# Order of elements in the normalising write of q and k, hybrid gMLP and dilated-attention block, 8 cores

## What was changed

The `scalar_tensor_tensor` that multiplies the projection in PSUM, the gain of the channel and the factor `lr` visits the same elements in another order. Before, it went residue by residue: the output was written in runs of n/d consecutive elements, and both float32 sources were read with a step of d elements. Now it goes token by token: both sources are read in their order, and consecutive elements of the bfloat16 output lie a whole residue row apart (T/d elements in `qT`, 128 + T/d in `kT`), with the next position after every d of them. The access patterns are [n/d, d] in place of [d, n/d]. With dilation 1 the order of elements is the same as before. Waits, buffers and the number of instructions stay.

```diff
-                ve_.scalar_tensor_tensor(dst[:, :, j0:j0 + n // d], bank["q", nn][:, 0:n].rearrange("p (j r) -> p r j", r=d),
-                                         cf_t[:, gc:gc + 1], lr[nn % 3][:, 0:n].rearrange("p (j r) -> p r j", r=d),
+                ve_.scalar_tensor_tensor(dst[:, :, j0:j0 + n // d].rearrange("p r j -> p j r"),
+                                         bank["q", nn][:, 0:n].rearrange("p (j r) -> p j r", r=d),
+                                         cf_t[:, gc:gc + 1], lr[nn % 3][:, 0:n].rearrange("p (j r) -> p j r", r=d),
                                          ALU.mult, ALU.mult).then_inc(ve_qk, 1)
```

## What the kernel has to compute

```
def _dilated_mixture(qkv, qn_g, kn_g):           # patterns (128, 1), (512, 4), (2048, 16)
    for p, (window, dilation) in enumerate(B_PATTERNS):
        q = _rmsnorm(qkv[:, :, p, 0], qn_g[p])   # 8 heads of 64
        k = _rmsnorm(qkv[:, :, p, 1], kn_g[p])
        o, lse = _dilated_window(q, k, qkv[:, :, p, 2], window, dilation)
...
h = _rmsnorm(x, norm_g[l])
proj = jnp.einsum('bsd,dn->bsn', h, w_in[l])
ya = _gmlp_sgu(a_u, a_v, ...) * jax.nn.silu(a_gate)
ya = jnp.einsum('bsc,cd->bsd', ya, w_oa[l])
yb = jnp.einsum('bsc,cd->bsd', _dilated_mixture(...) * jax.nn.silu(b_gate), w_ob[l])
merged = jax.nn.sigmoid(g_a) * ya + jax.nn.sigmoid(g_b) * yb
x = x + jnp.einsum('bsd,de->bse', merged, w_out[l])
```

## The kernel as it stood

| | before |
|---|---|
| median of three runs | 1066.59 us (1064.22 to 1089.28) |
| profiled execution, its own time | 1063.73 us |
| span of its slowest core (cores 1055.4 to 1062.4) | 1062.4 us |
| PE, busy over the 1061.4 us span of the page | 940.7 us, 89% |
| DVE, busy | 602.3 us, 57% |
| ACT, busy | 526.5 us, 50% |
| L882, 120 instructions on DVE | from 35.4 to 584.0 us |
| granted TensorE clock, mean of a core | 0.961 to 0.965 of full speed |

### One profiled run, no edit

The page is one execution under the profiler, slowest core; times in us unless marked ns, Lnnn a source line. Parts: engine busy times, 40 slices in busy tenths (PEclk is TensorE's granted clock), DMA queues, the critical chain, the costliest instruction groups (busy, mean ns, idle before and its releaser), DMA issues.

```text
span 1061.4 us, 20199 instructions; the slowest of 8 cores (1055.4 to 1062.4 us)
## 1 busy us (share of the span) xinstructions
PE 940.7 (89%) x7154; PEld 538.5 (51%) x7264; DVE 602.3 (57%) x894; ACT 526.5 (50%) x946; POOL 162.0 (15%) x161
## 2 busy tenths in 40 slices
PE   2658769998799988999888979899999999999898
PEld 1336454664566645666455834444444444444343
DVE  7736795557676576765777776856553222222233
ACT  5655867657676576765777365643332121221100
POOL 2000000010000100000010000025454333332100
PEclk9789889999899998999989989999999999999999
DMA  9942521140330403303058000004455734550187
GB/s 244 215 105 58 119 72 11 11 38 5 31 31 1 40 2 31 31 3 31 2 68 83 22 1 1 1 1 40 41 55 73 77 36 41 49 51 1 65 300 269
DMA packets 101617, 62.53 MB, mean 59 GB/s; under 512 B 88720, under 2 KB 92816, under 8 KB 101520
## 3 DMA queue, kind: packets, MB, share of 16 engines
q0 software_dynamic: 91728, 26.61, 25.4%
q1 hardware_dynamic: 7344, 25.71, 7.0%
q10 hardware_dynamic: 2448, 8.91, 2.6%
HBM read 79.44 MB, written 8.39 MB: 83 GB/s over the span
## 4 chain that ended last, share of the span: by engine, by line
PE 68%; ACT 11%; DVE 7%; issue 7%; DMA 5%; ACTq 0%; POOL 0%; DVEq 0%; another core or an unknown queue 0%; POOLq 0%; SPq 0%
PE ps L559 50%; PE ps L611 12%; DMA wr<-w_in 4%; ACT lr L763 3%; PE ps L645 2%; PE ps L629 2%; ACT E L772 2%; ACT lr L765 2%; ACT sq L754 1%; DMA xt<-xh 1%; DVE hb L861 1%; ACT junk L743 1%; PE ps L594 1%; PE ps L577 1%; ACT ty L790 1%
## 5 line engine op out<-in xcount | busy, mean ns | idle before, releaser
L559 PE MATMUL ps<-hTo,wr 128*128 128x512 bf16 x1860 | 437.1, 385 | 17.7 <-DVE hTo L866 8.4
L559 PEld LDWEIGHTS ps<-hTo,wr 128*128 128x128 bf16 x1920 | 185.0, 99 | 227.8 <-issue 26.0
L1049 POOL DMA_DIRECT2D wr<-w_in x72 | 63.7, 894 | 497.5 <-PE ps L611 335.6
L754 ACT ACTIVATE sq<-ps 128x512 bf16<-128x512 f32 (+1 forms) x120 | 69.9, 585 | 119.2 <-PE ps L559 118.5
L772 ACT ACTIVATE E<-ps 128x512 bf16<-128x512 f32 x192 | 102.5, 589 | 38.7 <-PE ps L629 38.5
L611 PE MATMUL ps<-wr,hTo 128*128 128x128 bf16 x1536 | 114.9, 230 | 5.4 <-ACT E L772 3.8
L611 PEld LDWEIGHTS ps<-wr,hTo 128*128 128x128 bf16 x1536 | 104.3, 123 | 8.9 <-issue 5.9
L1011 DVE SCALAR_TENSOR_TENSOR m<-ta,ps 128x512 f32<-128x512 f32 x32 | 22.0, 688 | 145.7 <-PE ps L559 145.7
L907 DVE TENSOR_TENSOR E<-E,cbt 128x512 bf16<-128x512 bf16 x192 | 72.9, 422 | 26.5 <-ACT E L772 26.3
L763 ACT ACTIVATE lr<-ps,cft 128x512 f32<-128x512 f32 (+1 forms) x120 | 81.4, 678 | 6.0 <-remote 3.1
L765 ACT ACTIVATE lr<-lr 128x512 f32<-128x512 f32 (+1 forms) x120 | 74.5, 621 | 11.0
(11 more groups left out here) (87 smaller groups left out, 1094.7 us busy)
## 6 DMA issues: line engine op xcount, KB each, us to landing
wr<-w_in POOLq DMA_DIRECT2D x72, 256.0 KB, 6.1
xt<-xh SPq DMA_DIRECT2D x16, 512.0 KB, 3.7
xf<-xo ACTq DMA_DIRECT2D x16, 512.0 KB, 5.6
out<-ot SPq DMA_DIRECT2D x16, 512.0 KB, 5.5
xt<-xo SPq DMA_DIRECT2D x12, 512.0 KB, 9.6
xtx<-xo SPq DMA_DIRECT2D x4, 512.0 KB, 11.9
Wv<-w_in POOLq DMA_DIRECT2D x2, 1024.0 KB, 14.8
wr<-w_oa POOLq DMA_DIRECT2D x8, 256.0 KB, 6.7
```

The lines of the kernel that those rows point to most:

```text
L559: mm = tn.matmul(bank[:, 0:n], lhs(kc), rhs(kc), start=(kc == 0), stop=(kc == nk - 1))
L754: sc.activation(sq[nq % 4][:, 0:n], bank["q", nq][:, 0:n], AF.Square).then_inc(ac_sq, 1)
L1049: gp.dma_start(out=wr[n % NW][:, 0:4 if what == "ob" else 8, :], in_=src).then_inc(d_w[n % NW], 16)
```

## Forecast, written ahead of the run

TensorE was taken as the busiest engine in the attention stages, mostly covering VectorE. Cheap writes gave 7 us plus 2, about 9 us off; weighted with no change or a small loss, 4 us off: 1062 us, range 1052 to 1071.

## On the chip

The kernel now needs 4.1% more time.

The changed kernel took 1109.74 us (median of four runs, 1106.98 to 1111.19), against 1066.68 us; the ratio is 1.0413, interval 1.0386 to 1.0441. The forecast of 1062 us, 1052 to 1071, did not hold: the change costs about 43 us. The ratios and intervals leave out a few runs in a slower state of the chip, such as the 1089.28 us of the kernel before.

What follows compares the result with a forecast made beforehand.

Steps and rivals of the forecast that it cites:

- the price of the written jumps: Bfloat16 normalising writes of dilation 4 and 16: about even odds of 0.75 us or today's reads' cost or more.
- The worst case that the prediction named: Jumping 2-byte normalising writes at about 2.1 us each, 84 us more VectorE work, some 1085 us; over 2% slower: 0.05.
- The inference from the accumulation: Accumulation jumping in one source and output, 1104 ns against 689 without jumps: a cost on either side, not added for both.
- The price of the read jumps: In 84 normalising writes of dilation 4 and 16, jumping float32 reads cost 0.34 us each, 29 us of VectorE time.
- The gain of a cheap write: If written jumps are cheap, TensorE's waits at the scores lose 7 us, others perhaps 2; best case about 9 us off.
- The 2 us expected from TensorE's waits for the normalised input tiles: TensorE's 40.3 us of waits for normalised tiles share VectorE's queue and may give 2 us with cheap writes.
- VectorE's time is mostly covered: In the attention stages TensorE is busiest, VectorE busy 66 to 69 of 100 us; only where TensorE waits counts.
- 0.34 us for each of 15 waits: TensorE's 15 waits for the writes at the scores, 17.0 us, each lose 0.34 us with cheap writes.
- a little: Queue ahead of the writes TensorE awaits at the scores: a small gain, within the 7 us in all.

## Review

### Why the prediction was wrong

The prediction put the change within 2%, at 1062 us. The kernel took 1109.74 us against 1066.68, 4.1% more. The main cause: 84 of the 120 normalising writes now scatter 2-byte elements at least 256 bytes apart, and such a write takes 2.49 us in place of 1.08. VectorE is held for some 103 us more in the attention stages, and TensorE, the engine that sets the end, waits 65.3 us for these writes in place of 19.7. Some of that replaces other waits: all of TensorE's waits grew by 34.3 us, and its busy time by 9 us, on a core whose granted clock was 0.955 against 0.961.

- **The step that failed is the price of the written jumps.** The forecast gave even odds to 0.75 us and to today's price or more, and so came to 4 us off. The write's price, alone on the chip with all other engines idle, was 2.49 us; so it is neither an effect of the order of the reads nor of traffic from other engines. The worst case that the prediction named had the right mechanism and was too small in both terms: 84 us more VectorE work where 103 were measured, and 18 us more time from it (1085 us), 0.22 us for each, where 0.42 were measured. These 1085 us lie outside the stated range, though within 2%; more than 2% slower had a chance of 0.05.
- **The inference from the accumulation was too broad.** The VectorE instruction that adds up the attention outputs jumps in one source and in its output and takes 1.1 us, and the prediction read from it that a written jump might cost no more than a read one. But its output is float32. On its own, a float32 write in token order (dilation 16) took 1.08 us and the bfloat16 one 2.49 us. The evidence was of the other element size.
- **The price of the read jumps was right.** 0.34 us each was forecast from 1084 against 741 ns; with reads and writes in order each write took 0.751 us. With dilation 16 it lies wholly in the factor tile in SBUF: jumps in the PSUM source alone left the instruction at 0.750 us, those in the SBUF source alone gave 1.065. The change also took the PSUM jumps away, which there were free. With dilation 4 only both together were run, 1.108 us.
- **The gain of a cheap write was sized well.** Without any jumps (the sort left out) the kernel took 1058.55 against 1064.8 us in the same comparison, 6 us off; the forecast was 7 to 9. The clock was higher as well (0.968 and 0.970 against 0.963 and 0.962), so the 6 us are not surely all the writes'. The 2 us expected from TensorE's waits for the normalised input tiles did not show: these were 41.9 us against 40.3.
- **"VectorE's time is mostly covered" failed for the large addition.** Taking 27.5 us off VectorE (602.3 to 574.8) gave 6 us, 0.23 us for each; adding 103 us cost 43, 0.42 for each. No small addition was run. In one stretch of the changed kernel VectorE was busy for 88 of 100 us, where it had been 69, and TensorE for 82 where it had been 95.
- **What waits.** With the old writes and an ordinary 1.35 us instruction ahead of each of the 84, the kernel took 1106.74 us, ratio 1.0386: VectorE's hold alone accounts for nearly all of the 1.0413. The two intervals (1.0365 to 1.0406, 1.0386 to 1.0441) overlap, and the hold was 99 us against 103, so no remainder is shown. With that instruction behind the write it took 1095.41 us, ratio 1.0278. So about seven tenths of this cost stay when each write itself is no longer and only what stands behind it is late: TensorE's waits for copies of the values rose there from 0 to 7.1 us, for writing the accumulators of the attention outputs from 8.9 to 16.9, and for the normalising writes, some of which stand behind the instruction added to the one ahead, from 19.7 to 29.8. The other three tenths come with the write's own later end, which keeps PSUM tiles and the next scores waiting. The prediction priced mainly the second, 0.34 us for each of 15 waits, and for the queue only "a little" there and 2 us elsewhere.

The Trainium skill, SBUF — State Buffer, section "Specifications (TRN2)", gives SBUF 16-byte lines, with at least two accesses to a line needed for full speed and a penalty for each crossing to a new one. For float32 writes the trace agrees: two to a line (8 bytes apart) took 0.750 us and one to a line 1.117. For bfloat16 writes it does not: with two to a line (8 bytes apart) a write already took 1.352 us. The section "Door 1: The DMA port swizzle" of the same page counts 4 float32 or 8 bfloat16 elements as a free step; both are 16 bytes, and they took 1.117 and 2.481 us, so the measurement decides.

### What to carry to other kernels

When data must be permuted by a VectorE pass, put the jumps on the side where they are cheap: in this kernel jumping float32 reads from PSUM (64 bytes) were free, those from SBUF cost 0.3 us per 512 elements, jumping 4-byte writes as much, and 2-byte writes 1.7 us. Take the price of a pattern only from a row with the same element size and the same side; if there is none, the untested side is the wide end of the range. An engine at 66 to 70% busy in a stage doesn't hide a large addition: some 100 us more on VectorE cost 0.31 to 0.42 us for each, less where the added work stood behind the release of the tiles than ahead of it. Its queue passes the delay to tasks that have nothing to do with the change.

### What the runs showed of the hardware

For 512 elements per partition, one instruction at a time with no other engine at work (medians):

| output | jump 4 B | 8 B | 16 B | 32 B | 64 B | token order |
|---|---|---|---|---|---|---|
| bfloat16 (0.750 us in order) | 0.785 | 1.352 | 2.481 | 2.353 | 2.439 | 2.490 to 2.493 |
| float32 (0.750 us in order) | in order | 0.750 | 1.117 | not run | 1.074 | 1.078 (dilation 16) |

- From 16 bytes on, the price hardly depends on the distance, and a scattered 2-byte element costs (2.49 - 0.75) / 512 = 3.4 ns more than one in order, a 4-byte element 0.6 to 0.7 ns. Why the smaller element is dearer, the runs don't tell.
- A one-source copy from PSUM to a scattered bfloat16 output took 2.434 us, so the second source isn't part of it.
- The instruction behind a scattered write starts 0.39 us before the write's recorded end and lasts longer, a copy 0.90 us in place of 0.69. That the write's tail causes it is likely, and no run isolates it.
